# Threshold search of the expert choice: ten rounds of three bits in place of fifteen rounds of two bits

### What is the reference?

```python
def expert_choice_moe(xn, router, w_gate, w_up, w_down):
    b, s, d = xn.shape
    cap = CAPACITY_FACTOR * s // N_EXPERTS            # 256
    probs = jax.nn.softmax((xn @ router).astype(jnp.float32), axis=-1)
    aff, idx = lax.top_k(jnp.swapaxes(probs, 1, 2), cap)
    bidx = jnp.arange(b)[:, None, None]
    xe = xn[bidx, idx]
    hid = jax.nn.silu(jnp.einsum('becd,edf->becf', xe, w_gate)) * jnp.einsum('becd,edf->becf', xe, w_up)
    ye = jnp.einsum('becf,efd->becd', hid, w_down) * aff[..., None].astype(xn.dtype)
    return jnp.zeros_like(xn).at[bidx, idx].add(ye)
```

### What was edited?

Each round settles three bits with seven candidates; there are ten rounds, the first seven by float sums and the last three by integer operations. The tile of comparison results takes seven rows of 256 in place of three, and the small tiles of candidates and totals are eight (seven) wide in place of four (three).

```diff
--- before.py
+++ after.py
@@ -1194,8 +1194,9 @@
 
 
         BITS = 30
-        ROUNDS = BITS // 2
-        LAST_SUMS = 11
+        ROUNDS = BITS // 3
+        LAST_SUMS = 7
+        WAYS = 8
         NT = SEQ // P
         BIG = 4096.0
         probs_turned, counted, totalled, bit_step, chain_sem, index_done = (
@@ -1207,16 +1208,16 @@
         z_done, z_turned = sem("z_done"), sem("z_turned")
 
         by_expert = vin[:, 0:256]
-        compared = h[:, 2304:3072].rearrange("p (j n) -> p j n", j=3)
-        count = stat[:, 24:27]
-        stands = stat[:, 27:30]
-        standing = stat[:, 30:31]
-        sums_ahead = stat[:, 32:36]
-        words = ints[:, 0:24].bitcast(U32)
-        cand = words[:, 0:4]
-        ahead = words[:, 8:12]
-        won = words[:, 4:5]
-        digits = [words[:, 12 + 4 * i:16 + 4 * i] for i in range(3)]
+        compared = h[:, 2304:4096].rearrange("p (j n) -> p j n", j=WAYS - 1)
+        count = stat[:, 24:31]
+        stands = stat[:, 31:38]
+        standing = stat[:, 38:39]
+        sums_ahead = stat[:, 40:48]
+        words = ints[:, 0:40].bitcast(U32)
+        cand = words[:, 0:8]
+        ahead = words[:, 8:16]
+        won = words[:, 16:17]
+        digits = [words[:, 24 + 8 * i:32 + 8 * i] for i in range(2)]
         spread_rhs = vin[:, 512:528]
         thr_row = vin[:, 528:544]
         above_total = vin[:, 544:560]
@@ -1522,34 +1523,34 @@
 
                 strips.open(dve=dve)
                 chain = Chain(dve, chain_sem)
-                for j in range(4):
-                    dve.memset(cand[:, j:j + 1], j << (BITS - 2))
+                for j in range(WAYS):
+                    dve.memset(cand[:, j:j + 1], j << (BITS - 3))
                     for r in range(LAST_SUMS, ROUNDS - 1):
-                        ins = dve.memset(digits[r - LAST_SUMS][:, j:j + 1], j << (BITS - 4 - 2 * r))
+                        ins = dve.memset(digits[r - LAST_SUMS][:, j:j + 1], j << (BITS - 6 - 3 * r))
                 chain(ins)
                 dve.wait_ge(probs_turned, 1)
                 chain(dve.tensor_copy(by_expert, bank(0, 0)[:, 0:256]))
                 for r in range(ROUNDS):
-                    place = BITS - 2 - 2 * r
-                    for j in range(3):
+                    place = BITS - 3 - 3 * r
+                    for j in range(WAYS - 1):
                         ins = dve.tensor_scalar(compared[:, j, :], by_expert, cand[:, j + 1:j + 2].bitcast(F32), None,
                                                 ALU.is_ge, ALU.add, accum_out=count[:, j:j + 1])
                     ins.then_inc(counted, 1)
                     if r < LAST_SUMS:
-                        dve.scalar_tensor_tensor(sums_ahead, ramp[:, 0:4], float(1 << (place - 2)),
-                                                 cand[:, 0:1].to_broadcast([P, 4]), ALU.mult, ALU.add).then_inc(bit_step, 1)
+                        dve.scalar_tensor_tensor(sums_ahead, ramp[:, 0:WAYS], float(1 << (place - 3)),
+                                                 cand[:, 0:1].to_broadcast([P, WAYS]), ALU.mult, ALU.add).then_inc(bit_step, 1)
                     elif r < ROUNDS - 1:
-                        dve.tensor_tensor(ahead, digits[r - LAST_SUMS], cand[:, 0:1].to_broadcast([P, 4]),
+                        dve.tensor_tensor(ahead, digits[r - LAST_SUMS], cand[:, 0:1].to_broadcast([P, WAYS]),
                                           ALU.bitwise_or).then_inc(bit_step, 1)
                     else:
-                        dve.tensor_tensor(ahead, cand[:, 0:1].to_broadcast([P, 4]), cand[:, 0:1].to_broadcast([P, 4]),
+                        dve.tensor_tensor(ahead, cand[:, 0:1].to_broadcast([P, WAYS]), cand[:, 0:1].to_broadcast([P, WAYS]),
                                           ALU.bitwise_or).then_inc(bit_step, 1)
                     dve.wait_ge(totalled, r + 1)
-                    dve.tensor_scalar(stands, bank(1, 0)[:, 0:3], CAP - 0.5, None, ALU.is_ge, ALU.add,
+                    dve.tensor_scalar(stands, bank(1, 0)[:, 0:WAYS - 1], CAP - 0.5, None, ALU.is_ge, ALU.add,
                                       accum_out=standing).then_inc(bit_step, 1)
                     if r < LAST_SUMS:
                         dve.wait_ge(bit_step, 3 * r + 2)
-                        dve.scalar_tensor_tensor(cand, standing.to_broadcast([P, 4]), float(1 << place), sums_ahead,
+                        dve.scalar_tensor_tensor(cand, standing.to_broadcast([P, WAYS]), float(1 << place), sums_ahead,
                                                  ALU.mult, ALU.add).then_inc(bit_step, 1)
                         dve.wait_ge(bit_step, 3 * r + 3)
                     else:
@@ -1557,7 +1558,7 @@
                         dve.wait_ge(bit_step, step + 2)
                         dve.tensor_scalar(won, standing, float(1 << place), None, ALU.mult).then_inc(bit_step, 1)
                         dve.wait_ge(bit_step, step + 3)
-                        dve.tensor_tensor(cand, ahead, won.to_broadcast([P, 4]), ALU.bitwise_or).then_inc(bit_step, 1)
+                        dve.tensor_tensor(cand, ahead, won.to_broadcast([P, WAYS]), ALU.bitwise_or).then_inc(bit_step, 1)
                         dve.wait_ge(bit_step, step + 4)
                 dve.tensor_scalar(spread_rhs, ident[:, 0:E], cand[:, 0:1].bitcast(F32), None, ALU.mult).then_inc(spread_in, 1)
                 dve.wait_ge(spread, 1)
@@ -1713,7 +1714,7 @@
                 last.then_inc(probs_turned, 1)
                 with pe.Fori(0, ROUNDS) as b:
                     pe.wait_ge(counted, b + 1)
-                    pe.matmul(bank(1, 0)[:, 0:3], same_expert[:, :], count, start=True, stop=True).then_inc(totalled, 1)
+                    pe.matmul(bank(1, 0)[:, 0:WAYS - 1], same_expert[:, :], count, start=True, stop=True).then_inc(totalled, 1)
                 pe.wait_ge(spread_in, 1)
                 pe.matmul(bank(1, 1)[:, 0:E], ones[:, :], spread_rhs, start=True, stop=True).then_inc(spread, 1)
                 pe.wait_ge(masks_done, 1)
```

### What did one profiled run look like?

The page is one execution under the profiler, slowest core; times in us unless marked ns, Lnnn a source line. Parts: engine busy times, 40 slices in busy tenths (PEclk is TensorE's granted clock), DMA queues, the critical chain, the costliest instruction groups (busy, mean ns, idle before and its releaser), DMA issues.

```text
span 2510.4 us, 29595 instructions
## 1 busy us (share of the span) xinstructions
PE 2366.8 (94%) x11944; PEld 1997.8 (80%) x11945; DVE 1352.6 (54%) x1504; ACT 1022.2 (41%) x1188; POOL 201.4 (8%) x186
## 2 busy tenths in 40 slices
PE   7999999999989999999963999999999999999996
PEld 7978888888778878787842888888888888888875
DVE  5343444444335455545446566666666666656674
ACT  4432222312134344444321445454544545444553
POOL 0000000000000000000001011111111001111223
PEclk9999999999999999999975999999999999999998
DMA  7743434342422616333132476666666666666795
GB/s 250 263 166 102 151 101 149 104 150 84 168 101 81 238 51 225 104 124 134 35 124 90 148 224 216 215 217 217 217 204 205 211 216 217 217 217 217 246 349 175
DMA packets 266097, 434.73 MB, mean 173 GB/s; under 512 B 14832, under 2 KB 145904, under 8 KB 266016
## 3 DMA queue, kind: packets, MB, share of 16 engines
q1 hardware_dynamic: 235392, 345.56, 40.9%
q0 software_dynamic: 23200, 87.41, 10.8%
q10 hardware_dynamic: 7424, 0.61, 0.3%
HBM read 373.65 MB, written 59.90 MB: 173 GB/s over the span
## 4 chain that ended last, share of the span: by engine, by line
PE 85%; issue 5%; DVE 4%; ACT 3%; DMA 2%; POOL 1%; SPq 0%; DVEq 0%; POOLq 0%; ACTq 0%
PE ps L198 19%; PE ps L200 19%; PE ps L199 19%; PE ps L1764 17%; PE ps L1765 9%; ACT w_hi L85 1%; PE ps L1096 1%; PE ps L1749 1%; DMA xs<-residual 1%; DVE xs L1648 1%; DVE w_lo L90 1%; ACT junk L565 1%; DMA w_raw<-in_xattn_w_kv 0%; DVE vin L778 0%; ACT junk L1478 0%
## 5 line engine op out<-in xcount | busy, mean ns | idle before, releaser
L90 DVE TENSOR_TENSOR w_lo<-w_raw,w_hi 128x2048 fp32r<-128x2048 f32 x300 | 687.0, 2291 | 642.9 <-ACT w_hi L85 641.5
L85 ACT ACTIVATE w_hi<-w_raw 128x2048 fp32r<-128x2048 f32 x300 | 574.2, 1915 | 693.2 <-PE ps L200 595.6
L1764 PE MATMUL ps<-act_lo,w_hi 128*128 128x512 f32 x1024 | 358.8, 396 | 8.4 <-DVE w_lo L90 6.4
L1764 PE MATMUL ps<-act_hi,w_hi 128*128 128x512 f32 x1024 | 360.3, 398 | 5.4 <-DVE act_hi L1607 2.7
L198 PE MATMUL ps<-w_hi,q_hi 128*128 128x512 f32 x800 | 314.0, 392 | 5.9 <-DVE vin L1622 3.1
L200 PE MATMUL ps<-w_hi,q_lo 128*128 128x512 f32 x800 | 311.5, 389 | 0.0
L199 PE MATMUL ps<-w_lo,q_hi 128*128 128x512 f32 x800 | 311.3, 389 | 0.0
L1765 PE MATMUL ps<-act_hi,w_lo 128*128 128x256 f32 x1024 | 285.7, 279 | 0.0
L1765 PE MATMUL ps<-act_lo,w_lo 128*128 128x256 f32 x1024 | 285.2, 278 | 0.0
L1764 PEld LDWEIGHTS ps<-act_lo,w_hi 128*128 128x128 f32 x1024 | 193.2, 189 | 56.3 <-DVE w_lo L90 6.7
L1764 PEld LDWEIGHTS ps<-act_hi,w_hi 128*128 128x128 f32 x1024 | 193.3, 189 | 54.5 <-issue 7.3
(11 more groups left out here) (250 smaller groups left out, 3047.8 us busy)
## 6 DMA issues: line engine op xcount, KB each, us to landing
w_raw<-in_moe_w_gate SPq DMA_DIRECT2D x64, 1024.0 KB, 5.0
w_raw<-in_moe_w_up SPq DMA_DIRECT2D x64, 1024.0 KB, 5.0
w_raw<-in_moe_w_down SPq DMA_DIRECT2D x64, 1024.0 KB, 5.1
w_raw<-in_conv_w_in SPq DMA_DIRECT2D x48, 1024.0 KB, 5.1
w_raw<-in_conv_w_out SPq DMA_DIRECT2D x16, 1024.0 KB, 11.3
w_raw<-query_by_keys SPq DMA_DIRECT2D x16, 1024.0 KB, 6.3
w_raw<-values_by_output SPq DMA_DIRECT2D x16, 1024.0 KB, 5.0
h<-in_x SPq DMA_DIRECT2D x6, 2048.0 KB, 10.2
```

The lines of the kernel that those rows point to most:

```text
L85: act.activation(self.hi[split], self.raw[raw], ACT.Copy).then_inc(self.hi_done, 1)
L90: dve.tensor_tensor(self.lo[split], self.raw[raw], self.hi[split].bitcast(F32), ALU.subtract).then_inc(self.lo_vector, 1)
L1764: pe.matmul(o, hi[:, k, c], xt[n][:, k, :], start=k == 0, stop=False)
```

### What were the times without the change?

| what | value |
|---|---|
| time, median of 3 runs | 2514.43 us (2509.54 to 2515.15) |
| profiled execution: its time | 2512.2 us |
| profiled execution: its span | 2510.4 us |
| TensorE matmul busy | 2366.8 us (94%) |
| VectorE busy | 1352.6 us (54%) |
| ScalarE busy | 1022.2 us (41%) |
| GpSimd busy | 201.4 us (8%) |
| mean granted TensorE clock | 0.974 |

### Faster or slower?

Change in run time: +0.20%.

| what | before | after |
|---|---|---|
| time, median of 12 runs | 2513.55 us (2509.54 to 2516.53) | 2518.81 us (2516.76 to 2521.22) |
| ratio after to before | | 1.0020, 95% interval 1.0013 to 1.0028 |
| span of the profiled execution | 2510.4 us | 2519.4 us |
| the search, first comparison to the multiply behind the last round | 36.27 us | 40.40 us |
| comparisons, rounds | 45, 15 | 70, 10 |

The kernel became slower by 0.20%. Taken of 2513.55 us, the ratio is 5.0 us, with an interval of 3.3 to 7.0 us; the two medians lie 5.3 us apart.

The account below looks back on a forecast made before the run. The serial search, VectorE and TensorE handing over, was taken to set the end: 10.0 us of comparisons less 6.0 us of tails, plus 0.1 us, gives 2514.4 + 4.1 = 2518.5 us. Range 2513 to 2522.5 us.

Parts of the forecast that it names:

- The search is serial, and nothing hides it: First comparison to the multiply behind the last round, 36.27 us: a microsecond more there is a microsecond more at the end.
- A comparison costs 0.40 us and a tail 1.17 or 1.36 us, whatever the number of candidates: Rounds of the search: 25 more comparisons add 10.0 us, five tails fewer save 6.0 us, net +4.0 us.
- The wider small operations and eight more constants: 0.1 us: In and ahead of the search: small operations of eight columns for four, eight more constants written; 0.1 us allowed.
- Behind the search everything keeps its order and its clock: Gather, first transposes and experts simply start later, at the same clock: 0.50 in the search, 0.80 where experts begin.
- The clock comes back later and costs 2 us more: Where the experts begin: clock back up to 4 us later, 2520.5 us; strongest way to over 0.2% slower, given 35%.
- The sum, 4.1 us, within 0.2%: Whole kernel: 4.1 us more, 2518.5 us, 0.16% slower; within 0.2% was given 62%.

### Why was the prediction right, and which steps behind the search were scatter?

The main cause: the change trades five short tails for 25 more comparisons in a stretch where nothing else can be done, and the comparisons cost more, 10.0 us for the 6.0 us of the tails. (A round is a few comparisons and then a tail: counts to TensorE, totals back, threshold, new candidates.) A comparison of 128x256 costs 0.40 us, a tail 1.17 us (1.36 us in the integer rounds). The search grew from 36.27 to 40.40 us, by 4.13 us, and the kernel went from 2513.55 to 2518.81 us (ratio 1.0020, interval 1.0013 to 1.0028), and in a second series of runs the ratio was 1.0018 (1.0009 to 1.0028).

- *The search is serial, and nothing hides it.* Held. Ten comparisons put behind the last round of the old search, a pure delay of 4.0 us, made the old kernel 3.8 us slower (1.5 to 6.0). Four more comparisons in each of its fifteen rounds lengthened the search by 24.0 us and the kernel by 26.9 us (23.2 to 31.0).
- *A comparison costs 0.40 us and a tail 1.17 or 1.36 us, whatever the number of candidates.* Held to 0.01 us a round: rounds of seven took 3.98 and 4.17 us where 3.97 and 4.16 were forecast. With ten rounds and only three comparisons in each, the search lasted 24.38 us, where these costs give 24.3 us and with 0.01 us a round for the wider operations 24.4 us, and the kernel, whose thresholds are then not those of the reference, took 2504.69 us against 2517.16 us of the old kernel in the same series of runs. The Trainium skill (Vector Engine (DVE) Microarchitecture Reference, 5.2 Measured stream behaviour on trn2) gives built-in operations 1.04 ns a column and about 75 ns an instruction, which makes, as an estimate, 342 ns for 256 columns. These comparisons, which also sum, measured 400 ns from start to start, and the measurement decides: by the Trainium skill's figure the change would have cost, as an estimate, 2.5 us (25 x 0.342 less 6.04), not 4.0.
- *The wider small operations and eight more constants: 0.1 us.* Held in size, but it is the operations of the ten rounds alone: the search is 4.13 us longer where comparisons and tails alone give 4.0. The operations that form the candidates take 0.17 us at eight columns and 0.16 us at four. The constants lie ahead of the search and cost next to nothing: from the first of them to the first comparison it is 1.25 us in both profiles of the old kernel, 1.28 and 1.24 us in the two of the changed one.
- *Behind the search everything keeps its order and its clock.* It held as far as two profiles of each kernel can tell. The first profile of the changed kernel seemed to contradict it, ending 9.0 us later: 0.6 us at the landing of the first gather, 1.2 us in the first expert, 0.7 us in the next fourteen, 2.3 us from the last transposes to the end. A second profile of the same kernel ended 2.2 us behind the kernel before, with the same 4.1 us in the search and none of the four, so the same program runs without them. They are scatter between executions; whether a longer search makes one of them more frequent is not shown. The one at the end came again (120.9 us in place of 118.1) with sixty comparisons added, and not with the pure delay.
- *The clock comes back later and costs 2 us more.* It was the rival for over 0.2%, and as an effect of the change it did not show. The full rate came for good 6.3 and 3.7 us after the first expert product in two executions of the changed kernel, 5.3 and 5.0 us in two of the old, and 3.1 us in the old one with the pure delay. The granted clock in the 20 us in which the experts begin was 0.76 and 0.91 in the changed kernel, 0.80 and 0.88 in the old. The Trainium skill (TensorE: Matmul & The Clock Gate, Part 1: The HAM clock gate) says that the number of slow products at the start differs from run to run and should not be fitted; the traces here agree.
- *The sum, 4.1 us, within 0.2%.* It lies inside both intervals, 5.0 us (3.3 to 7.0) and 4.5 us (2.3 to 7.0). The two ratios are on and just under the bound of 0.2%, so the 35% given to a rise above it was no idle reserve. That the forecast time of 2518.5 us lies 0.3 us from the measured 2518.81 us is partly luck: it started from 2514.4 us, the median of three runs, 0.9 us above that of twelve, and the measured rise of 5.0 us is 0.9 us above the forecast one. Both measured rises lie a little above 4.1 us. Whether the kernel behind the search adds half a microsecond on average stays open: between the kernel with ten rounds of three comparisons and one with fifteen rounds of seven, the time grew by 1.14 times what the search and its preparation did, with 0.99 to 1.29 possible.

### What carries over to other kernels?

A search that settles k bits a round with 2^k - 1 serial tests has a best k, and two figures of the trace give it: p, the time from the start of a test to that of the next, and t, the tail of a round. Here one bit costs, as an estimate from 0.40 and 1.17 us, 1.57 us with k = 1, 1.19 us with k = 2 and 1.32 us with k = 3; three bits would beat two only where the tail is over five times the pitch (from (3p + t)/2 = (7p + t)/3, t = 5p), and it was 2.9 times. And for an effect of 0.2%, one pair of profiles is not enough to tell where the time went: cut the spans at the same places, and take a second profile of each kernel before a step outside the changed stretch is given a cause.

### What was not expected of the hardware?

Two rates of the same products at the full clock. In the gate and up stage of an expert, TensorE runs 128 pairs of products, 512 and 256 columns. In the first expert of the kernel before, ten pairs take 3.47 us:

```profile
1388.47 0.39 PE L1764 MATMUL ps<-act_hi,w_hi 128*128 128x512 f32 x1
...
1391.94 0.39 PE L1764 MATMUL ps<-act_hi,w_hi 128*128 128x512 f32 x1
```

In the changed kernel, first profile, also ten pairs, they take 3.53 us:

```profile
1394.01 0.39 PE L1765 MATMUL ps<-act_hi,w_hi 128*128 128x512 f32 x1
...
1397.54 0.40 PE L1765 MATMUL ps<-act_hi,w_hi 128*128 128x512 f32 x1
```

At 0.353 us a pair in place of 0.347 us, 128 pairs take 0.8 us more. That is most of the 1.2 us by which the first expert was longer in this profile; the rest is one more pair at the lower clock, nine in place of eight. Whole experts show it in the start of the transposes (instruction durations min/median/max in ns, then first and last start in us), here in the kernel before: 68.6 us between the first two lines, 69.3 us between the last two.

```profile
L1749 PE MATMUL ps<-ident,vin x16: 272/273/273, 2115.5 to 2117.1; 128*128 128x128 f32 x16
L1749 PE MATMUL ps<-ident,h x16: 270/273/273, 2184.1 to 2185.7; 128*128 128x128 f32 x16
L1749 PE MATMUL ps<-ident,vin x16: 270/272/273, 2253.4 to 2255.1; 128*128 128x128 f32 x16
```

The granted clock is 1.00 in all these stretches and TensorE waits for nobody in the ten pairs; in each of the whole experts it waits 0.3 us. Among the experts between the first and the last, the number of the longer ones was one in either profile of the kernel before, two and none in the two of the changed kernel, and six in the one with the pure delay, where they make nearly all of the 4.5 us by which these experts took longer. This is one source of the several microseconds by which executions of one kernel differ. What picks the rate was not tried and stays open.
